# Final norm of a two-layer decoder trunk: an earlier middle mean, other engines for the scaling, and stores by quarters

### What is the reference?

```python
def rmsnorm(x, g):
    xf = x.astype(jnp.float32)
    y = xf * lax.rsqrt(jnp.mean(xf * xf, axis=-1, keepdims=True) + NORM_EPS) * g.astype(jnp.float32)
    return y.astype(x.dtype)

def trunk(x, ...):
    for i in range(DEPTH):
        h = rmsnorm(x, norm_mix[i])
        y = short_conv_mixer(h, ...) if i % 2 == 0 else sb_mixer(h, ...)
        x = x + y
        h = rmsnorm(x, norm_ffn[i])
        y, st = conv_ffn(h, ffn_prev[i], w_ffn_up[i], w_ffn_dw[i], b_ffn_dw[i], w_ffn_down[i])
        x = x + y
    return (rmsnorm(x, norm_final), ...)
```

### Which lines change?

Token block 1's second group of four squares is summed behind result 17 and not 18, its sums are copied out on ScalarE at 17 and not 20, its mean is folded behind 19 and not 22, and its root and reciprocal stand at 20 and not behind 23. Block 0's root stands at 15 (17 before), its reciprocal at 15 (18 before). VectorE scales all 8 slices of blocks 1 and 2 (4 and 8 before), GpSimd those of block 0 (and 4 of block 1 before). Each token block is stored in four quarters of the features, two on each queue, each as soon as its two slices are made.

```diff
-QUADS_IN = (6, 10, 14, 18, 22)
-MEANS_IN = ((16,), (14, 22))
+QUADS_IN = ((6, 10, 14, 18, 22), (6, 10, 14, 17, 22))
+MEANS_IN = ((16,), (14, 19))
 COPY_AT, ROOT_AT = (12, 20), 17
+FINAL_COPY_AT, FINAL_ROOT_AT = (12, 17), (15, 20)
-Y_BY_DVE = (0, 4, 8)
+Y_BY_DVE = (0, 8, 8)
...
-        def y_ready(engine, j):
-            engine.wait_ge(y_by_pool, sum(Y_BY_POOL[:j + 1]))
-            if Y_BY_DVE[j]:
-                engine.wait_ge(y_made, sum(Y_BY_DVE[:j + 1]))
+        def store_y(engine, half):
+            for j in range(TJ):
+                for q in (half, half + 2):
+                    rows = slice(q * KC // 4, (q + 1) * KC // 4)
+                    if Y_BY_DVE[j]:
+                        engine.wait_ge(y_made, sum(Y_BY_DVE[:j]) + rows.stop)
+                    else:
+                        engine.wait_ge(y_by_pool, sum(Y_BY_POOL[:j]) + rows.stop)
+                    engine.dma_start(y_out[rows, :, tokens(j)].rearrange("f p t -> p f t"),
+                                     y_rows[:, rows, tokens(j)]).then_inc(stored, 16)
...
-            for j in range(TJ):
-                y_ready(sp, j)
-                sp.dma_start(y_out[KC // 2:KC, :, tokens(j)].rearrange("f p t -> p f t"),
-                             y_rows[:, KC // 2:KC, tokens(j)]).then_inc(stored, 16)
+            store_y(sp, 0)
...
-                    if c in QUADS_IN:
-                        sum_four(nth, QUADS_IN.index(c))
+                    if c in QUADS_IN[nth // 4]:
+                        sum_four(nth, QUADS_IN[nth // 4].index(c))
...
-                    if c in COPY_AT:
-                        copy_sums(4, COPY_AT.index(c))
-                    if c == ROOT_AT:
-                        root(4, 0, MEAN_BANK)
-                root(4, 1, MEAN_BANK)
+                    if c in FINAL_ROOT_AT:
+                        root(4, FINAL_ROOT_AT.index(c), MEAN_BANK)
+                    if c in FINAL_COPY_AT:
+                        copy_sums(4, FINAL_COPY_AT.index(c))
                 copy_sums(4, 2)
                 root(4, 2, MEAN_BANK)
...
-            for j in range(TJ):
-                y_ready(act, j)
-                act.dma_start(y_out[0:KC // 2, :, tokens(j)].rearrange("f p t -> p f t"),
-                              y_rows[:, 0:KC // 2, tokens(j)]).then_inc(stored, 16)
-            act.wait_ge(stored, 16 * (3 + 2 * TJ))
+            store_y(act, 1)
+            act.wait_ge(stored, 16 * (3 + 4 * TJ))
...
-                    if c == ROOT_AT + 1:
-                        invert(4, 0)
+                    if c in FINAL_ROOT_AT:
+                        invert(4, FINAL_ROOT_AT.index(c))
                 for j in range(1, TJ):
-                    invert(4, j)
+                    if j == TJ - 1:
+                        invert(4, j)
                     dve.wait_ge(rstd_made, TJ * 4 + j + 1)
                     for f in range(Y_BY_DVE[j]):
```

### What does the profiler show before the change?

How to read it: one execution, slowest core, us unless ns; L and a number is a source line. 1 busy time by engine, 2 the same in 40 slices (tenths; PEclk the granted TensorE clock), 3 DMA queues, 4 the chain that set the end, 5 groups by cost and what they waited for, 6 DMA issues and landing times.

```text
span 2636.0 us, 40878 instructions
## 1 busy us (share of the span) xinstructions
PE 2577.5 (98%) x16934; PEld 2451.6 (93%) x16934; DVE 1423.8 (54%) x1430; ACT 533.9 (20%) x1081; POOL 719.0 (27%) x408
## 2 busy tenths in 40 slices
PE   7999999999999999999999999989999999999996
PEld 7999999999999999988888888669999999999995
DVE  8333446444444444466777777654644444444445
ACT  4000221000000000144444444432100000000012
POOL 4333333322322233321111111013233232223332
PEclk9999999999999999999999999999999999999998
DMA  4111111111111111121111111731111111111111
GB/s 141 42 48 48 47 43 49 46 43 48 48 33 48 48 48 48 52 97 59 42 41 41 41 41 41 240 123 41 49 48 41 48 48 33 48 49 48 48 44 67
DMA packets 62428, 149.07 MB, mean 57 GB/s; under 512 B 5570, under 2 KB 28866, under 8 KB 62274
## 3 DMA queue, kind: packets, MB, share of 16 engines
q1 hardware_dynamic: 56082, 130.35, 15.4%
q10 hardware_dynamic: 6192, 16.36, 1.6%
HBM read 128.91 MB, written 17.78 MB: 56 GB/s over the span
## 4 chain that ended last, share of the span: by engine, by line
PE 94%; DVE 4%; issue 1%; ACT 1%; DMA 0%; DVEq 0%; ACTq 0%
PE bank L520 28%; PE bank L524 28%; PE bank L523 28%; PE bank L767 3%; PE bank L705 3%; PE bank L738 2%; DVE total L1295 1%; DVE h_lo L1286 1%; PE bank L708 0%; DVE h_lo L1368 0%; PE bank L870 0%; DVE prod L1535 0%; DVE rstd L1300 0%; PE bank L839 0%; DVE y_rows L1362 0%
## 5 line engine op out<-in xcount | busy, mean ns | idle before, releaser
L520 PE MATMUL bank<-h_hi,w_hi 128*128 128x352 f32 x3648 | 1193.3, 327 | 18.9 <-DVE h_lo L1286 9.1
L524 PE MATMUL bank<-h_hi,w_lo 128*128 128x352 f32 x3648 | 1178.9, 323 | 0.0
L523 PE MATMUL bank<-h_lo,w_hi 128*128 128x352 f32 x3648 | 1173.6, 322 | 0.0
L496 POOL CAST w_hi<-raw 128x1024 fp32r<-128x1024 f32 x196 | 221.4, 1130 | 1861.8 <-PE bank L520 1817.7
L520 PEld LDWEIGHTS bank<-h_hi,w_hi 128*128 128x128 f32 x3648 | 686.3, 188 | 30.6 <-issue 20.5
L523 PEld LDWEIGHTS bank<-h_lo,w_hi 128*128 128x128 f32 x3648 | 690.5, 189 | 0.9 <-issue 0.2
L524 PEld LDWEIGHTS bank<-h_hi,w_lo 128*128 128x128 f32 x3648 | 688.0, 189 | 0.0
L498 POOL TENSOR_TENSOR w_lo<-raw,w_hi 128x1024 fp32r<-128x1024 f32 x196 | 486.9, 2484 | 15.7
L1422 DVE TENSOR_TENSOR x<-x,bank 128x1056 f32<-128x1056 f32 x174 | 218.2, 1254 | 321.9 <-PE bank L524 321.9
L520 PE MATMUL bank<-a_hi,w_hi 128*128 128x352 f32 x1056 | 343.4, 325 | 3.1 <-DVE x L1422 3.1
L523 PE MATMUL bank<-a_lo,w_hi 128*128 128x352 f32 x1056 | 340.7, 323 | 0.0
(11 more groups left out here) (123 smaller groups left out, 1641.7 us busy)
## 6 DMA issues: line engine op xcount, KB each, us to landing
raw<-weights SPq DMA_DIRECT2D x196, 512.0 KB, 3.5
x_spill<-x ACTq DMA_DIRECT2D x8, 528.0 KB, 6.1
k_out<-k_t ACTq DMA_DIRECT2D x8, 528.0 KB, 2.9
v_out<-v_t ACTq DMA_DIRECT2D x8, 528.0 KB, 2.7
x<-x_spill SPq DMA_DIRECT2D x8, 528.0 KB, 7.4
pages_hi<-cache_k SPq DMA_DIRECT2D x8, 512.0 KB, 6.3
pages_hi<-cache_v SPq DMA_DIRECT2D x8, 512.0 KB, 7.5
pages_lo<-cache_k SPq DMA_DIRECT2D x8, 512.0 KB, 7.3
```

Source lines behind the costliest of these rows:

```text
L496: nc.gpsimd.tensor_copy(w_hi[ring][:, :], raw[slot][:, :]).then_inc(w_high, 1)
L520: mm = nc.tensor.matmul(o, w_hi[w][:, c0:c0 + P], hi, start=first, stop=False)
L523: nc.tensor.matmul(o, w_hi[w][:, c0:c0 + P], lo, start=False, stop=False)
L524: return nc.tensor.matmul(o, w_lo[w][:, c0:c0 + P], hi, start=False, stop=last)
```

### How long did it take before?

| what | value |
|---|---|
| time, median of 3 runs | 2637.6 us |
| time of the profiled execution | 2637.77 us |
| its span | 2636.0 us |
| TensorE busy over the span | 2577.5 us (98%) |
| VectorE, ScalarE, GpSimd busy | 1423.8, 533.9, 719.0 us |
| last addition to x on VectorE (c = 23) | starts 2615.19 us |
| GpSimd scales block 0 (8 slices) | 2610.84 us, 7.20 us long |
| GpSimd scales 4 slices of block 1 | 2619.14 us, 4.42 us long |
| stores of y, SyncE's queue and ScalarE's queue | 3 each, 704.0 KB by the profile, median 4.7 and 5.2 us from issue to landing |

### Did it help?

Change in run time: -0.16%.

The changed kernel takes 2630.86 us and the kernel before 2635.64 us, both medians of 20 runs. The ratio is 0.9984 with a 95% interval of 0.9977 to 0.9990: 0.16% faster, some 4.2 us (2.6 to 6.1). By the bound used here (0.2%) that is no change, but it is clear of noise.

The account below looks back on a forecast made before the run. TensorE bounds the kernel up to the last down-projection, VectorE sets the end. VectorE gains 2.0 us and the stores take 3.0 to 3.5 us in place of 5.7: 4.5 us earlier, 2633.1 us, range 2631.0 to 2635.6.

Parts of the forecast that it names:

- The chances: Whole kernel: faster by over 0.2% 0.29, within 0.2% 0.67, slower 0.04.
- The stores: Behind the last multiplication: only the last quarter, 0.36 MB, is left, so 3.0 to 3.5 us in place of 5.7.
- GpSimd and VectorE at the same data: VectorE's scaling of block 1: four slices took 1.21 us each beside GpSimd; eight alone at 0.51 take 4.06 us.
- The earlier mean: VectorE's end: block 1's reciprocal leaves the tail, additions 21 to 23 end some 2.2 us later, VectorE gains 2.0 us.
- The forecast's last sentence on this: VectorE's end: gains 2.0 us, as 4.84 + 2.35 leave the tail, and 4.06 and the delays come in.
- Block 2's root just in time: Behind block 1's eight slices, which end at 2621.9 us: block 2's root is made by 2621.3.
- A queue that fills: ScalarE's stores behind the last root: six of 3.5 us, one after another, would give 2644 us; slower had chance 0.04.

### Why was the prediction nearly right?

The forecast was a gain of 4.5 us (0.17%) and 2633.1 us, from a time before of 2637.6 us in three runs. Measured were 0.16% and 2630.86 us. That median lies 0.14 us below the range of 2631.0 to 2635.6 us, since in 20 runs the kernel before itself came to 2635.64 us; the measured ratio applied to the 2637.6 us of the forecast gives 2633.4 us. The chances, most of them on a change within 0.2%, fit the outcome. That the two gains agree so closely is partly luck: the timed gain is known only to 2.6 to 6.1 us, and in the traces both parts of the gain came out above the forecast.

The main cause of the outcome is that two serial pieces of work at the very end became shorter: the tail of stores behind the last multiplication went from 5.70 to 2.98 us, and VectorE, whose work sets when that multiplication ends, was done 2.63 us sooner. Everything else in a kernel of 2636 us is as it was, which is why 5.35 us on the traces are only some 0.2% of the time.

- **The stores.** Forecast: with quarters only 0.36 MB are left behind the last multiplication, some 0.9 us of moving and 2 us of issue and completion, 3.0 to 3.5 us in place of 5.7 (the two terms add up to 2.9). Measured: 2.98 us. About two quarters, 0.76 MB, were in fact still to move when the last multiplication ended, for the last but one had been issued only 1.0 us earlier; as far as the positions show, it moved while the last one was still on its way to the DMA engines, so the tail stayed near that of one quarter. The quarters put alone into the kernel before took 2.9 us off its end with VectorE's part unchanged; halves put back into the changed kernel brought the tail back to 5.64 us. The Trainium skill, in "DMA: Bandwidth & Descriptors", section "Anatomy of one DMA — SWDGE (gpsimd) path", gives a transfer a fixed part of about 2.0 us and a part by size at 436 GB/s; these stores are issued by SyncE and ScalarE and not on the path of that section, yet an estimate from its figures, 2.8 us for one quarter and 5.3 us for the two halves taken as one transfer, lies near the 2.98 and 5.70 us of the traces.
- **GpSimd and VectorE at the same data.** Forecast: a multiplication takes 1.21 us beside GpSimd and 0.51 alone, so eight alone replace four shared ones at no cost. Measured: eight in 4.05 us against four in 4.84 us. Stores are not what slowed the four: eight took 4.06 us while the DMA engines moved 383 to 389 GB/s. With block 1's mean left late, giving all eight slices to VectorE still took 1.0 us off the end; with the mean early and four slices given back to GpSimd, four took 3.96 us. Reciprocals (2.35 us) and additions from PSUM (0.52 us) take the same time beside GpSimd and without it. The Trainium skill, in "SBUF — State Buffer", section "SBUF: two separate sides", says that a VectorE instruction with two SBUF inputs and a GpSimd instruction that reads SBUF need one pair of ports, which one of them holds for its whole length. On which instructions are slowed the traces agree, for of these only the multiplication reads two tensors from SBUF. On the whole length they do not: four multiplications of VectorE alone (0.51 us each) and four of GpSimd alone (0.90 us each) one after the other would take 5.6 us, and side by side all eight were through in 4.84 us, so the two overlapped in part (GpSimd's lengths in a profile are rough).
- **The earlier mean.** Forecast: block 1's reciprocal leaves the tail, but the first reciprocal holds up additions 16 and 17, TensorE waits 1.1 us, and the last addition ends 2.2 us later; VectorE gains 2.0 us in all. The order of the links was as forecast; the term that was mis-sized is this delay. TensorE waited 0.87 us, the last addition ended 1.63 us later, and VectorE gained 2.63 us. Part of the difference, 0.20 us, is a step that the forecast lacked: ScalarE no longer multiplies block 1 by the gain, so the copy behind square 12 comes sooner and result 15 with it. Most of the rest is that additions 21 to 23, in a row, took 1.3 us, where the forecast had 1.6 (2616.3 to 2617.9 us). The forecast's last sentence on this also does not add up: 4.84 and 2.35 us less 4.06 and a delay of 2.2 are 0.9 us and not 2.0. The 2.0 us follow from its positions, for a third piece left the tail, the 1.00 us in which VectorE waited for block 1's root behind the last addition. With the mean, root and reciprocal of block 1 and the root and reciprocal of block 0 put back to their late places the span ended 1.44 us later, so that is what the earlier mean was worth. With the first reciprocal moved behind addition 17 the end came 0.82 us sooner still, so the delay was real.
- **Block 2's root just in time.** Forecast: block 2's root is made 0.6 us before VectorE asks for it. Measured: 0.47 us before in the changed kernel, but 0.65 us late in the trace of the changed kernel with its stores put back to halves, where TensorE's granted clock stood at 1.2 GHz through the last matmuls. The forecast took the full clock for granted.
- **A queue that fills.** The way to a slower kernel was that ScalarE's first store is issued only behind the last root and six quarters of 3.5 us follow one another. The pile-up is real, but the quarters overlap: the DMA engines moved 383 to 389 GB/s from 2622 to 2628 us, no store took more than 4.3 us to land, and the tail was some 0.2 us longer than in the two kernels with a late mean (2.80 and 2.78 us). It is close, though: in the kernel with four slices of block 1 back on GpSimd the pile set the end, with a tail of 3.87 us. No run opened ScalarE's queue earlier, so what that would give is not shown.

The sum (4.5 us) and the 4.2 us of the timed runs agree more closely than either does with the 5.35 us of the traces. The interval of the timed gain, 2.6 to 6.1 us, holds both. How much of the 0.74 us that the half clock cost in the trace with the stores in halves falls on the average of the changed kernel's runs stays open.

### What carries over to other kernels?

The last transfer's size is serial time: cut the final store so that only a small piece waits for the last instruction, and open the queues early enough that the pieces have drained by then. Before work is shared between VectorE and GpSimd, look at the length of one instruction on either side: four shared multiplications took 4.84 or 3.96 us, eight alone 4.05 us. In a chain of short steps at the end, an instruction that is needed later (here a reciprocal of 2.35 us) should stand behind what other engines wait for.

### What did the runs show of the hardware?

- TensorE's granted clock fell from 2.4 to 1.2 GHz near the end at different places in programs with the same matmuls. Behind the same idle time of 1.92 us the last ten matmuls took 1.66 us (0.80 and 0.86) in one execution and 2.85 us (1.31 and 1.54) in another, and with a slack of 0.47 us this reached the end of the kernel.
- Two queues together stored from SBUF at up to 396 GB/s, and in the changed kernel VectorE's eight multiplications took 4.05 to 4.06 us whether the DMA engines moved 53 to 189 or 383 to 389 GB/s.
